# Matmuls of an identity ahead of nine waits of TensorE in a three-layer fp32 kernel

### What is the reference?

```python
x = layer_norm(ALPHA * x + attention_mixer(x, ...), ...)   # q, k, v, g = x @ w_in; (o * silu(g)) @ w_out
x = layer_norm(ALPHA * x + retention_mixer(x, ...), ...)   # the same shape of work, eight heads
...
mod = silu(c) @ w_mod + b_mod                              # sh1, sc1, g1, sh2, sc2, g2
h = rms_norm_2(x, norm_attn) * (1.0 + sc1) + sh1
...
x = x + g1 * mix                                           # mix = concat(swa, dsa) @ w_out
h = rms_norm_2(x, norm_ffn) * (1.0 + sc2) + sh2
u, g = split(h @ w_up)
x = x + g2 * ((silu(conv(u)) * g) @ w_down)
return rms_norm_2(x, norm_final)
```

### What does the change do?

A helper issues n matmuls of the 128 x 128 identity by itself into a PSUM bank that holds nothing needed. It is called at nine places with 19, 24, 15, 24, 28, 31, 75, 37 and 28 matmuls. Their result is never read. The last call has a wait for the last group's convolution ahead of it, which protects the bank.

```diff
+        def pe_fill(pe, to, n):
+
+            for _ in range(n):
+                pe.matmul(to[:, 0:P], ident[:, :], ident[:, :], start=True, stop=True)
+
...
             if first:
                 for c in range(CH):
                     between(c)
+                    if c == 1:
+                        pe_fill(pe, pair[1][0], 19)
+                pe_fill(pe, pair[1][0], 24)
             else:
                 pe_a_output(pe, i, between)
...
             with pe.Fori(1, A_KV) as i:
                 pe_attention(pe, i)
+            pe_fill(pe, turn[0], 15)
             pe_a_turn(pe, A_KV)
             pe_a_output(pe, A_KV)
+            pe_fill(pe, turn[0], 24)
...
             turn_groups(pe, 1, normalized, False)
             pe_retention(pe, 0)
+            pe_fill(pe, pair[1][0], 28)
             with pe.Fori(1, R_HEADS) as i:
                 pe_retention(pe, i)
             pe_r_turn(pe, R_HEADS)
+            pe_fill(pe, sc[0], 31)
             pe_r_output(pe, R_HEADS)
+            pe_fill(pe, turn[0], 75)
...
             pe_second_attention(pe)
+            pe_fill(pe, turn[0], 37)
             pe.wait_ge(sem("diag"), 2)
             turn_groups(pe, 3, lambda j: None, True)
             pe_feed_forward(pe, 0)
             with pe.Fori(1, FG) as f:
                 pe_feed_forward(pe, f)
+            pe.wait_ge(sem("f_conv"), FG)
+            pe_fill(pe, turn[0], 28)
             pe_f_output(pe, FG)
```

### What does the profiler show before the change?

One profiled execution on the slowest core, in us unless ns is written; L12 is line 12 of the kernel. 1 busy time (PEld: TensorE's weight loads), 2 busy tenths in 40 slices (PEclk: granted clock), 3 DMA queues, 4 the chain that ended last, 5 costly groups with the idle time before them and its releaser, 6 DMA issues.

```text
span 2374.8 us, 28815 instructions
## 1 busy us (share of the span) xinstructions
PE 2256.8 (95%) x10606; PEld 1859.7 (78%) x10606; DVE 1682.7 (71%) x1865; ACT 986.0 (42%) x1001; POOL 135.1 (6%) x193
## 2 busy tenths in 40 slices
PE   8799998989999999999879899989999999999996
PEld 7688886878888888888658678777888888888885
DVE  6688887887867777778774557886556666666556
ACT  4544442433334333434323356444444434444442
POOL 2011010010000000000001001000000000000000
PEclk9899999999999999999988999999999999999998
DMA  8777776587777778677726545454555555555552
GB/s 290 241 257 252 251 256 209 198 290 249 272 264 268 265 250 292 236 264 263 250 92 206 151 133 161 135 184 142 180 191 188 183 194 182 189 186 185 190 185 103
DMA packets 262119, 503.38 MB, mean 212 GB/s; under 512 B 16801, under 2 KB 70353, under 8 KB 261168
## 3 DMA queue, kind: packets, MB, share of 16 engines
q1 hardware_dynamic: 230656, 382.39, 48.7%
q0 software_dynamic: 31120, 119.14, 14.6%
q10 hardware_dynamic: 288, 1.11, 0.1%
HBM read 498.90 MB, written 3.69 MB: 212 GB/s over the span
## 4 chain that ended last, share of the span: by engine, by line
PE 53%; issue 36%; DVE 5%; DMA 3%; ACT 2%; POOL 0%; SPq 0%; DVEq 0%; ACTq 0%; POOLq 0%
PE pair_t L400 15%; PE pair_t L402 15%; PE pair_t L401 15%; DVE w_lo L394 1%; PE turn L508 1%; DMA raw<-in_attn_w_in_dram 1%; PE sc L737 1%; DVE m_acc L980 1%; ACT w_hi L389 1%; PE sc L729 1%; PE sc L1506 1%; PE sc L593 0%; PE sc L611 0%; PE turn L1515 0%; DMA rows<-in_ln_bias_dram 0%
## 5 line engine op out<-in xcount | busy, mean ns | idle before, releaser
L394 DVE TENSOR_TENSOR w_lo<-raw,w_hi 128x2048 fp32r<-128x2048 f32 (+1 forms) x371 | 824.5, 2225 | 544.4 <-ACT w_hi L389 539.7
L389 ACT ACTIVATE w_hi<-raw 128x2048 fp32r<-128x2048 f32 (+1 forms) x371 | 691.1, 1864 | 1100.6 <-DMA raw<-in_ret_w_in_dram 363.1
L400 PE MATMUL pair_t<-w_hi,x_hi 128*128 128x512 f32 (+2 forms) x2112 | 824.0, 390 | 19.2 <-DVE w_lo L394 18.2
L402 PE MATMUL pair_t<-w_hi,x_lo 128*128 128x512 f32 (+2 forms) x2112 | 810.7, 384 | 0.0
L401 PE MATMUL pair_t<-w_lo,x_hi 128*128 128x512 f32 (+2 forms) x2112 | 810.3, 384 | 0.0
L400 PEld LDWEIGHTS pair_t<-w_hi,x_hi 128*128 128x128 f32 x2112 | 401.3, 190 | 102.5 <-DVE w_lo L394 21.4
L402 PEld LDWEIGHTS pair_t<-w_hi,x_lo 128*128 128x128 f32 x2112 | 400.8, 190 | 78.2
L401 PEld LDWEIGHTS pair_t<-w_lo,x_hi 128*128 128x128 f32 x2112 | 401.3, 190 | 74.0 <-issue 0.2
L980 DVE SCALAR_TENSOR_TENSOR m_acc<-m_raw,csilu,m_acc 128x1024 f32<-128x1024 f32 x180 | 230.8, 1282 | 3.8 <-DMA m_raw<-in_w_mod_dram 0.4
L400 PE MATMUL pair_t<-w_hi,f_hh 128*128 128x512 f32 x352 | 140.0, 398 | 7.1 <-DVE f_hl L2236 7.1
L402 PE MATMUL pair_t<-w_hi,f_hl 128*128 128x512 f32 x352 | 138.3, 393 | 0.0
(11 more groups left out here) (334 smaller groups left out, 2018.7 us busy)
## 6 DMA issues: line engine op xcount, KB each, us to landing
m_raw<-in_w_mod_dram POOLq DMA_DIRECT2D x96, 1024.0 KB, 6.8
raw<-in_ret_w_in_dram SPq DMA_DIRECT2D x192, 512.0 KB, 4.6
raw<-in_w_up_dram SPq DMA_DIRECT2D x176, 512.0 KB, 4.3
raw<-in_w_down_dram SPq DMA_DIRECT2D x88, 512.0 KB, 4.5
raw<-in_attn_w_in_dram SPq DMA_DIRECT2D x64, 512.0 KB, 4.8
raw<-in_ret_w_out_dram SPq DMA_DIRECT2D x64, 512.0 KB, 5.0
raw<-in_w_in_dram SPq DMA_DIRECT2D x56, 512.0 KB, 4.6
raw<-in_attn_w_out_dram SPq DMA_DIRECT2D x32, 512.0 KB, 5.5
```

The lines of the kernel that those rows point to most:

```text
L389: act.activation(chunk(w_hi, c, width), chunk(raw, c, width), ACT.Copy).then_inc(sem("hi"), 1)
L394: v.tensor_tensor(chunk(w_lo, c, width), chunk(raw, c, width), chunk(w_hi, c, width).bitcast(F32), ALU.subtract).then_inc(sem("lo"), 1)
L400: pe.matmul(to, xh, wh, start=start, stop=False)
L402: return pe.matmul(to, xl, wh, start=False, stop=stop)
```

### How fast was the old version?

| | |
|---|---|
| time, median of 3 runs | 2382.22 us (2378.36 to 2387.04) |
| the profiled execution | 2376.76 us, span 2374.8 us |
| TensorE matmul busy | 2256.8 us, 95% |
| VectorE busy | 1682.7 us, 71% |
| ScalarE busy | 986.0 us, 42% |
| granted TensorE clock, mean | 0.977 |
| chain that ended last | TensorE 53%, issue 36%, VectorE 5% |

### What happened to the run time?

The edit hardly moved the run time (-0.49%).

The changed kernel takes 2369.24 us (median of 5 runs, 2368.33 to 2373.49) against 2382.22 us: 0.9951 of the time before, 95% interval 0.9936 to 0.9965, so 13 us less, between 8 and 15. The profiled span went from 2374.8 to 2366.4 us and the mean granted clock from 0.977 to 0.990. TensorE is busy 2307.8 us, 98% of the span, against 2256.8 before: the fills (the added identity matmuls) count as busy, so the number says nothing of speed.

A forecast was written before the change was run, and what follows sets the result against it. TensorE, busy 95% of the span, was taken to set the time nearly everywhere. Gains behind its waits summed to 17.5 us, less 2.5 us for later waits for w_lo: 15 us, so 2367 us, range 2357 to 2378.

The forecast's parts named there:

- The waits stay, the clock changes: At TensorE's idle stretches: the added matmuls leave the waits as they are; only TensorE's clock when a wait ends can change.
- A fill matmul costs 0.224 us and the fills hold the clock: In the filled waits: 0.224 us a matmul at full clock, 75 taking 16.8 us against 17.5; the fill expected to hold the clock.
- The turns after the two waits for diag, the row scales of a norm, gain 3.0 and 2.2 us: Turns behind the diag waits: starting at full rate, they gain 3.0 us and some 2.2 us.
- The products after four waits gain 1.7 us each: Products behind four waits: each gains 1.7 us from the clock, 6.8 us together.
- The first fill's own 0.5 us: First fill, in the first attention head: a gain of only 0.5 us, since a wait for w_lo follows.
- The end of attention gains 2.5 us: Transposes and products at attention's end: a gain of 2.5 us.
- The turns after the norm gain 2.5 us: Turns behind the norm: a gain of some 2.5 us.
- 2.5 us off for later waits for w_lo: Deduction from the summed gains: 2.5 us swallowed by later waits for w_lo.
- the terms for the norm and for attention's w_lo: Two gains in the sum: some 2.5 us for turns after the norm, 1.7 us for products after attention's wait for w_lo.
- The 15 us forecast: Whole kernel: total gain expected from all the fills, 17.5 us less 2.5 us, giving 2367 us.

### Why was the prediction right, and where a step of it missed?

The main cause of the 13 us is the clock at the end of the waits. Before, TensorE left its long waits at 1.2 GHz (granted clock 0.50), and the work that all else was waiting for ran at half rate for 3 to 6 us, at the end of attention for 9. In the trace with the fills, 0.6 to 0.9 us of idle time is left ahead of that work in eight of the nine places, and it starts at 2.4 GHz: behind the longest wait the first 16 records take 1.88 us from start to start in place of 3.58. With every fill cut to a quarter, so that 3 to 13 us of idle time stay, the kernel took 2382.55 us, 1.0003 of the time before. The Trainium skill says in "TensorE: Matmul & The Clock Gate", Part 1, that idle is the throttled state and activity releases it; the trace agrees, at half rate behind 13.39 us of idle time and full rate behind 0.60.

- **The waits stay, the clock changes:** right. In the trace of the changed kernel all nine fills ended before what they waited for.
- **A fill matmul costs 0.224 us and the fills hold the clock:** right; 75 took 16.91 us.
- **The turns after the two waits for diag, the row scales of a norm, gain 3.0 and 2.2 us:** right, 2.90 and 2.09.
- **The products after four waits gain 1.7 us each:** two places did, behind the wait for r_ol, the low part of the last retention head's result (1.76), and at the end of the feed-forward (1.62). The stretch with retention's wait for the weights' low part, w_lo, gained 2.38 us in the first trace, but 0.78 in a repeat of the changed kernel and as little in two further kernels with this fill (0.83 and 0.78). In those three the clock fell at the start of the stretch, around a 1.95 us wait for the input's low part, x_lo (in the repeat, starts 0.43 us apart from 423.91 to 426.47 us). Attention's gained nothing: a step that missed. The first fill let TensorE arrive sooner, w_lo came when it always did, 2.31 us stayed idle, and the products started 0.43 us apart. The first fill's own 0.5 us went into the same wait. With these two fills left out the ratio to the time before was 0.9952, beside 0.9947 with them.
- **The end of attention gains 2.5 us:** 3.14, and 1.87 in the repeat, where the clock fell in a 1.57 us wait.
- **The turns after the norm gain 2.5 us:** missed, 0.46. They did run at full rate, but VectorE did not keep up, and TensorE waited 1.94 us for x_lo (timeline of TensorE after the change):

```profile
415.25 1.09 PE L466 MATMUL turn<-ident,z 128*128 128x128 f32 x8 [0.82 <-ACT z L908]
416.18 1.04 PE L466 MATMUL sc<-ident,z 128*128 128x128 f32 x8
417.06 1.04 PE L466 MATMUL pair_t<-ident,z 128*128 128x128 f32 x8
417.93 1.04 PE L466 MATMUL turn<-ident,z 128*128 128x128 f32 x8
420.91 0.50 PE L400 MATMUL pair_t<-w_hi,x_hi 128*128 128x512 f32 x1 [1.94 <-DVE x_lo L483]
```

  The timeline of VectorE after shows the chain that it waited on, x_mid and x_lo in turn with no idle time:

```profile
417.77 0.99 DVE L496 TENSOR_SCALAR x_mid<-sc,par 128x256 f32<-128x256 f32 x2
418.67 0.68 DVE L483 TENSOR_TENSOR x_lo<-x_mid,x_hi 128x512 fp32r<-128x512 f32 x1
419.27 0.98 DVE L496 TENSOR_SCALAR x_mid<-sc,par 128x256 f32<-128x256 f32 x2
420.18 0.68 DVE L483 TENSOR_TENSOR x_lo<-x_mid,x_hi 128x512 fp32r<-128x512 f32 x1
```

- **2.5 us off for later waits for w_lo:** the deduction was of the wrong kind. What came back was mostly clock: 5.1 us between the second block's first product and the turn of its keys, b_kadup, 2.6 in the repeat. The 80-column products there took 16.2 us where they had taken 14.4, all busy, at a clock of 0.64 for 0.72; the wait for i_q, ahead of them, ended at half rate. This loss was no accident of one trace: the stretch took 110.37 to 113.58 us in all four kernels with most or all of the fills at full length, against 107.77 before and 107.52 with quartered fills. Why these products are slower behind full fills is not shown.
- **The time:** 2367 was forecast and 2369.24 measured. That it came so near is partly luck: the terms for the norm and for attention's w_lo were too high, the clock falling elsewhere was left out, and the two traces differ by only 8.4 us.

What stays open is the size of the gain. The first 80 us, which lie ahead of every fill, alone varied by 5 us over all traces, the fastest being that of the kernel before. Counted from there (the first turn of a_p) to the end, the four traces with fills at full length (the changed kernel, its repeat, the kernel without the first two, the one with more) are 8.1 to 10.0 us shorter than that of the kernel before, the one with quartered fills 0.7. The 15 us forecast lie above that, and the median's 13 also hold some us that these traces do not place.

### What carries over to other kernels?

In this kernel a long wait of TensorE was paid twice when critical work followed it: the wait, and some microseconds at half rate. Matmuls into a free PSUM bank took the second payment back where they reached nearly to the wait's end, at 1.6 to 3 us a place, and only where TensorE set the time behind it; look at which engine feeds the next step before pricing one, and expect part of the gain to come back where the clock falls later. Filling every small wait is not worth it from these runs: longer filling of one wait and fills in two more gave 2366.44 us beside 2368.53, no difference that the times could show.

### What did the runs show of the hardware?

The length of a short wait did not decide whether the clock fell. Behind a wait of 3.35 us for f_g, the gate half of the feed-forward, the turn ran at full rate before the change, its first 8 records in 1.09 us; behind 2.77 us at the same place after the change it fell to half rate inside the turn (1.36 us), and behind 2.47 us in a repeat of the changed kernel it ran at half rate throughout (1.97). The wait for a_ol, the low part of the last attention head's result, was 1.57 us in two executions of the changed kernel, and its products started at full rate in one (0.23 us apart) and at half rate in the other (0.43). The Trainium skill's page "TensorE: Matmul & The Clock Gate", Part 1, "What's actually happening", states that the monitor's window runs freely and is not reset by the kernel, so that the moment of a change depends on where in it the work lands; these pairs agree with that.

The clock also fell while TensorE was busy without a gap, in the 80-column products of the second block: a mean of 0.59 to 0.72 over 14.4 to 17.5 us in all six traces (before, changed, repeated, quartered, without two fills, with more), and the time of the stretch went with it.
